# Gate ahead of the recurrence, bonus in its fourth iteration, identity added in Z, mixtures and decays placed elsewhere

### Which function is being tuned?

```python
xx = jnp.pad(h, ((0, 0), (1, 0), (0, 0)))[:, :-1] - h
xm = h[None] + xx[None] * mix[:, None, None, :]        # six mixtures
xr, xw, xk, xv, xa, xg = xm[0], xm[1], xm[2], xm[3], xm[4], xm[5]
r = xr @ w_r; k = xk @ w_k; v = xv @ w_v
w_log = -jax.nn.softplus(-(w0 + jnp.tanh(xw @ w1) @ w2)) - 0.5
a = jax.nn.sigmoid(a0 + (xa @ a1) @ a2)
g = jax.nn.sigmoid(xg @ g1) @ g2                       # the gate
...
k = k * (1.0 + (a - 1.0) * k_a)
decay = jnp.exp(-jnp.exp(w_log))
y = wkv7_scan(rh, decay, kh, vh, -kk, kk * ah)         # the recurrence
yn = ((yf - mu) * lax.rsqrt(var + RWKV_LN_EPS)) * lnx_g + lnx_b
bonus = (jnp.sum(rh * kh * r_k, axis=-1, keepdims=True) * vh)
return ((yn + bonus) * g) @ w_o
```

### Which lines change?

- The gate products stand in front of the first iteration; ScalarE copies each result to SBUF (`gT`). The second part of `g2`, 32 rows, is multiplied with all 128 rows; the rest is zero.
- The bonus products stand in the fourth iteration with 128 rows instead of 16, one pair after each of four levels. VectorE's and ScalarE's steps of gate and bonus (`biased`, `gains`) stay in the fifth. The value `vT` and the key `kT` change memory, since `vT` now holds the bonus.
- ZZ is evicted by VectorE, which adds the identity; the sum with D falls away, and ScalarE and VectorE each copy one half of the new D.
- The mixtures for w1 and a1 are spread three, three, two over key products; w1, a1, w2 and a2 move, w2 and a2 in two halves.
- The products of r and kk with the decays are made for the first two chunks in front, and for the other three in VectorE's first iteration.
- In the recurrence `fill` and the last `updates` and `from_state` move; GK has two buffers instead of three.

```diff
-MIXED_IN = [[(1, 2 * i), (1, 2 * i + 1)] for i in range(4)] + [[(2, 0), (2, 1), (2, 2)], [(2, 3), (2, 4), (2, 5)], [(2, 6), (2, 7)],
-                                                               [(3, k) for k in range(4)]]
+MIXED_IN = [[(1 + i // 3, k) for k in ((0, 1, 2), (3, 4, 5), (6, 7))[i % 3]] for i in range(6)] + [[(3, k) for k in range(4 * j, 4 * j + 4)]
+                                                                                            for j in range(2)]
...
             # TensorE, keys
-                if i == 3:
+                if i == 2:
                     mixed("w1", 1, ("rk_w1_2", 0), 0, 64)
+                if i in (4, 5):
+                    lora(0, "w2", i - 4)
                 if i == 5:
-                    lora(0, "w2")
-                if i == 6:
                     mixed("a1", 2, ("rk_a1_2", 0), 0, 64)
             keys(KT - 2)
-            lora(1, "a2")
+            lora(1, "a2", 0)
...
             # TensorE, in front of the recurrence
             bonus(KT - 1)
+            for k in range(KT):
+                b = opened()
+                if k == 0:
+                    pe.wait_ge(s_gpl, 2)
+                (c, end, w), = tiles(("ga", k), ("rk_g2_2", 0), (0,), [(k * P, P)])
+                weights(c)
+                i = mm3(b.ap[:, 0:T2], w, GP.at(0, T2), True, False)
...
+                (c, end, w), = tiles(("gb", k), ("rk_g2_2", 0), (P,), [(k * P, P)], 32, True)
+                weights(c)
+                i = mm3(b.ap[:, 0:T2], w, GP.at(T2, T2), False, True)
...
+            def bonuses(l):
+                for k in (2 * l, 2 * l + 1):
+                    b = opened()
...
+                    ends(mm(b.ap[:, 0:T2], con(0, "ET", 1024)[:, k * P:k * P + P], bon), ("bon", k))
...
             # TensorE, iteration c
-                else:
-                    pe.wait_ge(*taken["bonus"])
-                    gate(0)
-                    gate(1)
                 off_diagonal(c, 1)
                 if new:
                     gram("br", c + 1, aT)
-                else:
-                    gate(2)
+                if c == NW - 2:
+                    bonuses(0)
                 doubled(c, 1)
...
             # ScalarE
-                act.wait_ge(s_mm, done["z", c, l])
-                for z in range(2):
-                    took(("z", c, l, z), act.activation(by_half(ZZ)[:, z, :, 0:n], v3(psum_of("z", c, l, z)[:, 0:256], 4)[:, :, 0:n], ACT.Copy))
+            def doubled(c, l):
...
+                    took(("dd", c, l, 0), act.activation(by_half(DL[c % 2])[:, 0, :, 0:n], v3(psum_of("dd", c, l, 0)[:, 0:256], 4)[:, :, 0:n],
+                                                         ACT.Copy))
...
             # VectorE
+            def decayed(k, part, signal):
+                dve.wait_ge(s_Bf, k + 1)
+                o, l = by_chunk(rT, k)[part], by_chunk(Lc, k, 1)[part]
+                dve.tensor_tensor(o, o, l, ALU.mult)
+                o, l = by_chunk(kkT, k)[part], by_chunk(Lc, k, 0)[part]
+                dve.scalar_tensor_tensor(out=o, in0=o, scalar=-1.0, in1=l, op0=ALU.mult, op1=ALU.mult).then_inc(signal, 1)
...
-                for o, l in zip(by_chunk(rT, k), by_chunk(Lc, k, 1)):
-                    dve.tensor_tensor(o, o, l, ALU.mult)
-                dve.wait_ge(s_Bf, k + 1)
-                for o, l in zip(by_chunk(kkT, k), by_chunk(Lc, k, 0)):
-                    t = dve.scalar_tensor_tensor(out=o, in0=o, scalar=-1.0, in1=l, op0=ALU.mult, op1=ALU.mult)
-                t.then_inc(s_fr, 1)
+                decayed(k, 0, s_fr)
...
+            def off_diagonal(c, l):
...
+                    took(("z", c, l, z), dve.tensor_tensor(by_half(ZZ)[:, z, :, 0:n], v3(psum_of("z", c, l, z)[:, 0:256], 4)[:, :, 0:n],
+                                                           every(id2[:, 0:n], 4), ALU.add))
...
-                        took(("dd", c, l, hf), dve.tensor_tensor(d, v3(psum_of("dd", c, l, hf)[:, 0:256], 4)[:, :, 0:n], d, ALU.add))
+                took(("dd", c, l, 1), dve.tensor_copy(by_half(DL[c % 2])[:, 1, :, 0:n], v3(psum_of("dd", c, l, 1)[:, 0:256], 4)[:, :, 0:n]))
...
+                if c == 0:
+                    for k in range(4):
+                        decayed(k, 1, s_fd)
                 doubled(c, 2)
...
+                if c == 0:
+                    for k in range(4, KT):
+                        decayed(k, 1, s_fd)
                 doubled(c, 3)
```

More of the change, by code:

```diff
@@ L278, in build @@
         xn = hn[:, :, 1:1 + T2]
-        aT, kT = (v3(alloc(sB, n, KT * T2)[:, :], KT) for n in ("aT", "kT"))
-        vT = v3(vT_[:, :], KT)
+        aT, vT = (v3(alloc(sB, n, KT * T2)[:, :], KT) for n in ("aT", "vT"))
+        kT = v3(kT_[:, :], KT)
         kkr = v4(alloc(sE, "kkr", 2 * KT * T2, side="right")[:, :], 2, KT)
@@ L309, in build @@
         GP = Pair(gp_[:, 0:2 * T2], gp_[:, 2 * T2:4 * T2])
-        GK = [v4(alloc(sK, f"GK{z}", 1536)[:, :], 2, 4) for z in range(2)] + [v4(hn_[:, 0:1536], 2, 4)]
+        GK = [v4(alloc(sK, f"GK{z}", 1536)[:, :], 2, 4) for z in range(2)]
+        gT = v3(hn_[:, 0:KT * T2], KT)
         sK.close()
@@ L430, in build @@
         s_amx, s_aex, s_asm, s_apn = (sem(n) for n in ("s_amx", "s_aex", "s_asm", "s_apn"))
-        s_rn, s_xx, s_z = sem("s_rn"), sem("s_xx"), sem("s_z")
+        s_rn, s_xx, s_z, s_zp = (sem(n) for n in ("s_rn", "s_xx", "s_z", "s_zp"))
         s_mx, s_mh, s_mlv, s_mlp = (sem(n) for n in ("s_mx", "s_mh", "s_mlv", "s_mlp"))
@@ L463, in closed, with tiles @@
                 free.append(b)
-            def tiles(name, key, rows, cols, kp=P):
+            def tiles(name, key, rows, cols, kp=P, filled=False):
                 at = []
@@ L756, in keys, with lora @@
                     closed(bc["keys"], "keys")
-            def lora(j, name):
+            def lora(j, name, part):
                 pe.wait_ge(s_lpl, j + 1)
-                for k in range(KT):
+                for k in range(4 * part, 4 * part + 4):
                     dense((name, k), LP, T2, 1, (f"rk_{name}_2", 0), k * P, P, kp=64, xo=j * T2)
@@ L798, in tensor @@
                 mixed(("rr", i), 3, ("rk_w_r_2", 0), i, parts=i == 0)
+                if i == 0:
+                    lora(1, "a2", 1)
                 if i == 1:
@@ L829, in gram @@
                 bb = [opened(), opened()]
+                if c == 2:
+                    pe.wait_ge(s_fd, KT)
                 for q, z, hf in heads:
@@ L1013, in varied @@
                 closed(b, ("yv", c))
[L1015 to L1030, removed]
+            def bonuses(l):
+                for k in (2 * l, 2 * l + 1):
+                    b = opened()
+                    if k == 0:
+                        pe.wait_ge(*taken["bonus"])
+                    ends(mm(b.ap[:, 0:T2], con(0, "ET", 1024)[:, k * P:k * P + P], bon), ("bon", k))
+                    closed(b, ("bon", k))
             for c in range(NW):
@@ L1059, in tensor @@
                     gram("kr", c + 1, kT)
-                else:
-                    gate(4)
-                    gate(5)
+                if c == NW - 2:
+                    bonuses(1)
                 doubled(c, 2)
-                if old:
-                    fill(c - 1)
                 if new:
@@ L1070, in tensor @@
                 off_diagonal(c, 3)
-                if not new:
-                    gate(6)
                 if c > 1:
                     keep(c - 1)
+                if c == NW - 2:
+                    bonuses(2)
                 doubled(c, 3)
@@ L1080, in tensor @@
                     first(c + 1)
-                else:
-                    gate(7)
+                if c == NW - 2:
+                    bonuses(3)
                 if old:
@@ L1552, in scalar @@
             for i in range(KT):
[L1553 to L1556, removed]
                 ahead(("rk", i))
-                if i == 4:
+                if i == 3:
                     act.wait_ge(s_mm, done["w1"])
@@ L1575, in scalar @@
                 took(("rk", i), act.activation(kkT[:, i, :], psum_of("rk", i)[:, 0:T2], ACT.Copy, scale=par("rk_k_k_2", 0, i=i)))
-            ahead(("a2", KT - 1))
-            for k in range(KT):
+                if i in (4, 5):
+                    for k in range(4 * i - 16, 4 * i - 12):
+                        ahead(("w2", k))
+                        gates("w2", sw, "rk_w0_2", k)
+            ahead(("a2", 3))
+            for k in range(4):
                 gates("a2", aT, "rk_a0_2", k)
-                if k < 4:
-                    mixture(3, 4 + k)
             act.wait_ge(*taken["keys"])
@@ L1592, in scalar @@
                 took(("rr", i), act.activation(rT[:, i, :], psum_of("rr", i)[:, 0:T2], ACT.Copy))
+                if i == 0:
+                    for k in range(4, KT):
+                        ahead(("a2", k))
+                        gates("a2", aT, "rk_a0_2", k)
                 mixture(4, i)
@@ L1611, in scalar @@
             took("g1b", act.activation(gl[0:32, T2:2 * T2], psum_of("g1b")[0:32, 0:T2], ACT.Sigmoid))
```

(150 more changed lines are left out.)

56 lines of the change are left out of this document (32 added, 24 removed).

### What did one profiled run look like?

One profiled execution on the slowest core, in us unless ns is written; L12 is line 12 of the kernel. 1 busy time (PEld: TensorE's weight loads), 2 busy tenths in 40 slices (PEclk: granted clock), 3 DMA queues, 4 the chain that ended last, 5 costly groups with the idle time before them and its releaser, 6 DMA issues.

```text
span 1711.6 us, 35709 instructions
## 1 busy us (share of the span) xinstructions
PE 1578.9 (92%) x14631; PEld 1479.2 (86%) x14631; DVE 1105.2 (65%) x1646; ACT 835.0 (49%) x1448; POOL 334.0 (20%) x351
## 2 busy tenths in 40 slices
PE   7787899999999968988996999999999988899998
PEld 7774799999999967877765999999999966499998
DVE  7964577666766475894447766557665669576753
ACT  6565554455444346734533544444444434664542
POOL 0602221112111142343200211011111113221100
PEclk9885899999999988999967999999999988799999
DMA  7540155554555532320001555545555522055553
GB/s 249 165 136 1 52 186 182 190 187 153 186 173 180 178 112 93 118 99 4 4 27 45 176 175 173 185 161 173 173 175 187 178 87 74 1 180 190 184 187 123
DMA packets 67698, 235.34 MB, mean 138 GB/s; under 512 B 8272, under 2 KB 11472, under 8 KB 67536
## 3 DMA queue, kind: packets, MB, share of 16 engines
q1 hardware_dynamic: 66096, 231.31, 40.6%
q10 hardware_dynamic: 1440, 1.76, 0.4%
HBM read 230.94 MB, written 1.05 MB: 136 GB/s over the span
## 4 chain that ended last, share of the span: by engine, by line
PE 81%; DVE 10%; issue 5%; ACT 3%; POOL 1%; DMA 0%; DVEq 0%; POOLq 0%; ACTq 0%
PE ps L496 78%; PE ps L504 1%; DVE w_lo L1856 1%; PE ps L868 1%; DVE xraw L2239 1%; DVE cacc L1982 1%; ACT sR L1430 1%; DVE kkr L2309 0%; POOL sq L2742 0%; DVE sR L2640 0%; DVE sR L2624 0%; DVE rs L2380 0%; DVE sw L2256 0%; DVE hn L2227 0%; DVE sR L2630 0%
## 5 line engine op out<-in xcount | busy, mean ns | idle before, releaser
L1856 DVE TENSOR_TENSOR w_lo<-w_raw,w_hi 128x1024 fp32r<-128x1024 f32 x434 | 597.7, 1381 | 81.2 <-ACT w_hi L1270 81.2
L1270 ACT ACTIVATE w_hi<-w_raw 128x1024 fp32r<-128x1024 f32 x434 | 455.9, 1051 | 207.0 <-PE ps L496 200.3
L496 PE MATMUL ps<-x_hi,w_hi 128*128 128x272 f32 (+1 forms) x1800 | 520.9, 289 | 11.7 <-DVE w_lo L1856 11.7
L496 PE MATMUL ps<-x_lo,w_hi 128*128 128x272 f32 (+1 forms) x1800 | 517.6, 288 | 0.0
L496 PE MATMUL ps<-x_hi,w_lo 128*128 128x272 f32 (+1 forms) x1800 | 517.6, 288 | 0.0
L496 PEld LDWEIGHTS ps<-x_hi,w_hi 128*128 128x128 f32 x1800 | 343.2, 191 | 16.7 <-DVE w_lo L1856 12.3
L496 PEld LDWEIGHTS ps<-x_hi,w_lo 128*128 128x128 f32 x1800 | 342.9, 190 | 0.0
L496 PEld LDWEIGHTS ps<-x_lo,w_hi 128*128 128x128 f32 x1800 | 342.1, 190 | 0.4
L496 PE MATMUL ps<-f_prod_hi,w_lo 128*128 128x272 f32 (+1 forms) x880 | 251.0, 285 | 0.0
L496 PE MATMUL ps<-f_prod_hi,w_hi 128*128 128x272 f32 (+1 forms) x880 | 250.8, 285 | 0.0
L496 PE MATMUL ps<-f_prod_lo,w_hi 128*128 128x272 f32 (+1 forms) x880 | 250.2, 284 | 0.0
(11 more groups left out here) (396 smaller groups left out, 2337.8 us busy)
## 6 DMA issues: line engine op xcount, KB each, us to landing
w_raw<-w_dram SPq DMA_DIRECT2D x434, 512.0 KB, 3.4
h<-x_dram SPq DMA_DIRECT2D x4, 256.0 KB, 5.8
out_dram<-h SPq DMA_DIRECT2D x1, 1024.0 KB, 4.7
cs<-consts_dram SPq DMA_DIRECT2D x1, 704.0 KB, 7.5
cs<-consts_dram ACTq DMA_DIRECT2D x1, 552.5 KB, 3.3
cs<-consts_dram SPq DMA_DIRECT2D x1, 436.0 KB, 9.4
cs<-consts_dram SPq DMA_DIRECT2D x1, 400.0 KB, 3.1
Xc<-kcT ACTq DMA_DIRECT2D x2, 128.0 KB, 5.2
```

Of the source, the lines that this page charges most:

```text
L496: return pe.matmul(o, lhsT, rhs, start=start, stop=stop)
L1270: act.activation(hi_at(n), raw_at(n), ACT.Copy).then_inc(s_hi, 1)
L1856: dve.tensor_tensor(lo_at(n), raw_at(n), hi_at(n).bitcast(F32), ALU.subtract).then_inc(s_lo, 1)
```

### How fast was the old version?

| | |
|---|---|
| median of three runs | 1711.12 us (1709.47 to 1717.46) |
| the profiled execution: its time, its span | 1713.48 us, 1711.6 us |
| busy: TensorE, weight loads, VectorE, ScalarE, GpSimd | 92%, 86%, 65%, 49%, 20% |
| chain that ended last, by engine | TensorE 81%, VectorE 10%, issue 5%, ScalarE 3% |
| mean granted TensorE clock | 0.939 |

### What did the forecast say?

Small TensorE, ScalarE and VectorE steps were taken to set the pace inside the recurrence, VectorE in front of it. The terms -12 -7 +4 -8 -6 = -29 gave 1682 us; predicted 1683 us, range 1664 to 1704.

### Did it help?

The kernel now needs 1.1% less time.

The changed kernel took 1689.91 us (median of four runs, 1688.58 to 1694.52) against 1710.3 us for the kernel before: ratio 0.9885, 95% interval 0.9856 to 0.9913, 20.4 us faster. The profiled execution's span is 1688.9 us. TensorE stays at 92% busy; its mean granted clock rose from 0.939 to 0.951, the first sign of where the time came from.

What follows compares the result with a forecast made beforehand.

Steps and rivals of the forecast that it cites:

- The gate's move: Fifth iteration without gates 26 us less; gate in front +10, bonus in the fourth +4: net -12 us.
- The evenly spread mixtures: Stretch at 650 to 680, TensorE idle 6 us at clock 0.77: even mixtures, gates per half return about 8 us.
- The decays: Half the decay products leave the stretch at 740 to 760, -7 us; return in the first iteration, +4 us.
- The identity in Z: Recurrence levels: each about one 0.35 us step shorter, most covered by other TensorE work; -6 us over 25 levels.
- The way to slower: Recurrence at half clock from its second iteration, four iterations about 11 us longer each: 1726 us; chance of slower 0.08.

### Why was the prediction right, and where its steps were off?

The prediction was 1683 us, in a range of 1664 to 1704; measured were 1689.9, 20.4 us less than before. Its total of 29 us was the sum of five steps. The total was two fifths larger than the gain: the largest step had nearly the right size for the wrong reason, and the mixtures, the decays and the identity in Z were all put too high.

**The main cause: the number of rows in the gate and bonus products, mostly through TensorE's clock.** Before, the fifth iteration took 42.8 us because TensorE ran its gate and bonus products mostly at half clock (0.50, 1.2 GHz), while being busy 5.00 of 5 us. With 128 rows in place of 32 and 16 and nothing else changed, the kernel before fell from 1709.3 to 1696.6 us and that iteration to 28.3 us, at the full clock. With the rows alone undone in the changed kernel, the time went back from 1689.9 to 1699.5 us. So the rows make about half of the gain or somewhat more, 9.6 to 12.7 of 20.4 us.

Most of this is the clock, but not all. With 32 rows in every second group of three gate matmuls a group began every 0.57 us at a granted 1.00, and with 128 rows in all of them every 0.375 us, which over the sixteen groups is an estimated 3 us. The clock fell to 0.50 after that, at 754 to 756 us, in the middle of the gate products. The Trainium skill, "TensorE: Matmul & The Clock Gate", section "What's actually happening", says that the clock follows how busy the engine has been recently. The profile's busy time does not tell the two kernels apart there (2.00 of 2.00 us in both just before the fall), its count of matmuls does (12 against 18). Whether the rows themselves or the thinner succession let the clock fall stays open. So does what began the half clock of the kernel before: it set in at 862 to 863 us, before the first gate product, and the traces suggest that the rows bear on how long it lasts. It lasted until about 890 us with few rows; with 128 rows in the same place it did not come in one trace and lasted some 3 us in another.

**The gate's move.** The step read: 26 us off the fifth iteration, 10 back in front, 4 for the bonus in the fourth, net -12. The traces show -22.9, +6.9 (with the gate put back the first iteration began so much sooner) and +4.8, net -11.2. The sum was right by luck and the reason wrong: the half clock had been read in the trace (0.50 at 870 to 875 us), but was taken for a property of the place, and the edit that fills the rows was not priced. The 6 us put for the gate's 48 matmuls in front held (5.9 us from the first start to the last), but the price was read from products of 128 rows: with 32 rows in half of them they took 12.6. The +4.8 is not the bonus alone: with ScalarE evicting Z, and the clock at 1.00 in that iteration, the same bonus products made it 26.0 us long, 1.8 more than before. With the rows filled, the place itself is worth about 3 us (1693.3 us with the gate back in the fifth iteration). A row was misread on the way: the fourth iteration was taken to begin at 839.28 us, but the transpose there is that of its second level, so it took 24.2 us and not 18.3. The 17 us expected of the fifth without gates became 19.9.

**The evenly spread mixtures.** The step said 8 us. With them put back alone the kernel took 1693.9 us: about 4 us, 4.7 in the trace from the first normalised block on. The stalls shrank as forecast (TensorE idle 4.5 of 30 us instead of 6.0 in the stretch at 650, clock 0.94 against 0.77), but a part is made up in what follows: the last key was normalised 7.3 us later, the output product began 4.7 us later.

**The decays.** The step said 7 us off the value products and 4 back in the first iteration. The traces show 2.0 (38.2 to 36.2 us from the last normalised key to the sigmoid of g1b) and 4.5 back, so by these two numbers this part costs 2.5 us where it was to give 3. It was not run by itself, and both numbers hold other changes: with the mixtures put back, but the decays as changed, the stretch of 38.2 us took 34.7. In the front part half of the decay products left VectorE, but the slowness of what stays grew. VectorE's groups over the value products, kernel before:

```profile
L1856 DVE TENSOR_TENSOR w_lo<-w_raw,w_hi 128x1024 fp32r<-128x1024 f32 x7 | 8.5, 1212 | 0.0
L2306 DVE TENSOR_TENSOR kkr<-kkr,Lc 128x162 f32<-128x162 f32 x7 | 6.3, 904 | 0.0
```

Changed kernel:

```profile
L1878 DVE TENSOR_TENSOR w_lo<-w_raw,w_hi 128x1024 fp32r<-128x1024 f32 x8 | 13.7, 1716 | 0.0
```

GpSimd's products of a and k with the growth ran against the long decay products before; now they run against the lo part of the weights, 1716 ns in the mean instead of 1212. Seven of these eight began while a GpSimd product of 0.8 us was running and took 1.78 or 1.79 us; the one that did not took 1.21. The products that left, 904 ns each in front before, take 367 ns in the first iteration, away from GpSimd's products:

```profile
L2284 DVE TENSOR_TENSOR kkr<-kkr,Lc 128x162 f32<-128x162 f32 x8 | 2.9, 367 | 0.0
```

The Trainium skill, "GPSIMD Engine Reference", section "Specifications", says that GpSimd shares its SBUF interfaces with VectorE and contends with VectorE instructions that have two SBUF inputs; the 1.79 us beside GpSimd and 1.21 us without it agree. TensorE's clock was 0.52 at 746 to 748, after a wait (busy 0.64 of 2 us at 742 to 744). This half clock cost about 1.5 us: the last dense products took 6.2 us where they took 4.7. It cannot be put down to the moved decays: the wait before these products was longer in the kernel before (2.5 us against 2.0) and the clock stayed at 1.00, and with the rows alone filled in that kernel the half clock came there as well.

**The identity in Z.** The step said 6 us over 25 levels. It gave nothing that can be measured: without it the changed kernel took 1687.5 us (1684.5 to 1694.0), with it 1689.9. The step that failed is "each level is shortened": Z moved to an engine that often has other work in front of it, as two reciprocals of 1.5 us at the start of the fifth iteration. TensorE's waits for Z and D together were 16.4 us with the identity and 11.5 without it in the same kernel (6.9 in the kernel before).

**The way to slower**, half clock through four iterations, did not come: the second to fifth were granted 1.00, 1.00, 0.94 and 1.00.

By the runs, the filled rows (10 to 13 us), the mixtures (4) and the gate's place (3) add up to 17 to 20 of the 20.4 us; the shares under 5 us are as small as the intervals.

### What carries over to other kernels?

Where the granted clock is low though TensorE is busy all the time, count its matmuls per us as well, and look at how many rows they use before moving them: filling the rows with zeros cost two memsets here and gave most of what the move seemed to give. An eviction handed to another engine is worth what that engine has in front of it at that moment, not what the eviction takes. And where two engines slow each other, as VectorE and GpSimd here, taking away one of the slowed instructions can pass the slowness on to the next.

### What was not expected of the hardware?

- The clock fell in the middle of a stretch in which TensorE was busy 2.00 of 2.00 us: 1.00 at 752 to 754, 0.50 from 756 on, with 32 rows in every second group of three matmuls; with 128 rows it stayed at 1.00. At 752 to 754 the first did 12 matmuls and the second 18.
- Going from matmuls of 128 rows to matmuls of 32 and back delayed their starts at the full clock: 0.57 us from group to group instead of 0.375, though a single matmul took no longer.
- Between VectorE and GpSimd the later one was delayed: VectorE's lo part of the weights took 1.79 us instead of 1.21 when a GpSimd product was already running; a GpSimd product that began just after VectorE's took 1.76 us instead of 0.86, and VectorE's 1.22 (634.48 and 634.57 us in the kernel before).
- A matmul of 272 columns with 128 rows took hardly longer than one with 16: the shortest times are 392 ns (bonus products of the changed kernel) and 387 ns (spread of the key norms before).
- One and the same kernel's runs differ with the clock: the kernel with 128 rows in the bonus alone ran between 1692.8 us (mean clock 0.956) and 1710.6 us (0.943).
